# One turn bank and two gate banks in both attentions of a third block, with the next scores issued between the two heads' transposes

### What does this kernel compute?

```python
# MLA, for each head and each block of 128 queries
s = einsum('bqhd,bkhd->bhqk', qi, k) * scale
s = where(kpos <= qpos, s, NEG)
p = softmax(s); o = einsum('bhqk,bkhd->bqhd', p, v)
# NSA: three branches, gated
o = g[..., 0, :] * o_c + g[..., 1, :] * o_s + g[..., 2, :] * o_w
# both attentions, merged
merged = sigmoid(g_mla_merge) * y_mla + sigmoid(g_nsa_merge) * y_nsa
```

### Which lines change?

Both attentions of the third block turn into bank 6 alone. The gate tiles made along them alternate between banks 0 and 1. A turn now waits for the copy of the turn before it, where it waited for the copy of the one before that. In these two attentions the scores of step s + 2 stand between the turn of head 0 and the turn of head 1. The wait of the second turn for the evacuation of the earlier gate tile in bank 1 falls away. The first two blocks' attentions, which turn one tile a step, keep their order.

```diff
-            b = i % {"gate_b0": 2, "gate_b1": 2, "gate_mla1": 1, "gate_nsa1": 1}.get(name, 4)
+            b = i % {"gate_b0": 2, "gate_b1": 2, "gate_mla1": 2, "gate_nsa1": 2}.get(name, 4)
...
         def turn_bank(which, s, j):
-            return ps[6] if which < DEPTH else ps[(6, 1)[(turns(which, s) + j) % 2]]
+            return ps[6]
...
                     i, bk = turns(which, s) + j, turn_bank(which, s, j)
-                    in_turn = 1 if diff else 2
-                    if i >= in_turn:
-                        pe.wait_ge(sem("pT_made"), TURNS[which] + i - in_turn + 1)
+                    if i >= 1:
+                        pe.wait_ge(sem("pT_made"), TURNS[which] + i)
                     pe.wait_ge(*c.next("att_made"))
                     if which == DEPTH and i == 0:
                         pe.wait_ge(sem("heads_made"), 16)
-                    if which >= DEPTH and i == 1:
-                        pe.wait_ge(*evacuated(ST["gate_mla0" if which == DEPTH else "gate_nsa0"][1] + 1))
...
                 for s in range(len(steps)):
-                    for j in range(1 if diff else 2):
-                        turn(s, j)
+                    turn(s, 0)
                     if s + 2 < len(steps):
                         scores(s + 2)
+                    if not diff:
+                        turn(s, 1)
                     for at in plan[s]:
                         piece(*at)
                     if s >= 1:
```

### What did one profiled run look like?

One profiled execution on the slowest core, in us unless ns is written; L12 is line 12 of the kernel. 1 busy time (PEld: TensorE's weight loads), 2 busy tenths in 40 slices (PEclk: granted clock), 3 DMA queues, 4 the chain that ended last, 5 costly groups with the idle time before them and its releaser, 6 DMA issues.

```text
span 2550.5 us, 30124 instructions
## 1 busy us (share of the span) xinstructions
PE 2510.7 (98%) x11883; PEld 2028.4 (80%) x11883; DVE 1410.6 (55%) x1960; ACT 928.2 (36%) x1346; POOL 63.1 (2%) x75
## 2 busy tenths in 40 slices
PE   8999999999999999999999999999999989999999
PEld 6788888888888877888888888878777557888887
DVE  5556356644556655645664445586654766743433
ACT  5422333322334443123342233445543554422222
POOL 5000000000000000000000000020000000100000
PEclk9999999999999999999999999999999999999999
DMA  4122223434443222222333333223221101232222
GB/s 162 66 83 89 93 99 108 156 133 149 148 149 116 87 83 67 100 86 96 107 135 124 118 110 132 100 85 100 99 99 67 38 30 67 99 99 85 99 97 99
DMA packets 38132, 258.76 MB, mean 101 GB/s; under 512 B 4224, under 2 KB 4480, under 8 KB 7680
## 3 DMA queue, kind: packets, MB, share of 16 engines
q1 hardware_dynamic: 32832, 226.92, 26.1%
q10 hardware_dynamic: 5152, 30.20, 3.3%
q0 software_dynamic: 32, 0.00, 0.0%
HBM read 255.01 MB, written 2.10 MB: 101 GB/s over the span
## 4 chain that ended last, share of the span: by engine, by line
PE 91%; DVE 5%; ACT 2%; issue 1%; DMA 0%; DVEq 0%; ACTq 0%; SPq 0%
PE ps L1957 64%; PE ps L1981 9%; PE ps L2005 5%; PE ps L2183 5%; PE ps L2125 2%; PE ps L2167 1%; PE ps L2146 1%; DVE w_lo L1106 1%; DVE small L1281 1%; PE ps L2403 1%; ACT pads L649 1%; PE ps L2419 1%; DVE pads L1320 1%; PE ps L2223 1%; DVE ps L1279 0%
## 5 line engine op out<-in xcount | busy, mean ns | idle before, releaser
L1106 DVE TENSOR_TENSOR w_lo<-raw,w_hi 128x2048 fp32r<-128x2048 f32 x209 | 479.8, 2296 | 322.6 <-ACT w_hi L558 272.0
L1957 PE MATMUL ps<-a_hi,w_hi 128*128 128x512 f32 x1408 | 550.5, 391 | 1.9 <-DVE qt L1346 1.6
L1957 PE MATMUL ps<-a_lo,w_hi 128*128 128x512 f32 x1408 | 547.9, 389 | 0.0
L1957 PE MATMUL ps<-a_hi,w_lo 128*128 128x512 f32 x1408 | 547.9, 389 | 0.0
L558 ACT ACTIVATE w_hi<-raw 128x2048 fp32r<-128x2048 f32 (+1 forms) x199 | 378.3, 1901 | 408.7 <-PE ps L1957 340.0
L1957 PEld LDWEIGHTS ps<-a_hi,w_hi 128*128 128x128 f32 x1408 | 264.3, 188 | 58.7 <-DVE qt L1346 2.0
L1957 PEld LDWEIGHTS ps<-a_lo,w_hi 128*128 128x128 f32 x1408 | 264.3, 188 | 55.6 <-issue 1.0
L1957 PEld LDWEIGHTS ps<-a_hi,w_lo 128*128 128x128 f32 x1408 | 264.3, 188 | 54.9
L1957 PE MATMUL ps<-f_hi,w_hi 128*128 128x512 f32 x708 | 275.5, 389 | 1.2 <-DVE w_lo L1106 1.2
L1957 PE MATMUL ps<-f_hi,w_lo 128*128 128x512 f32 x708 | 275.4, 389 | 0.0
L1957 PE MATMUL ps<-f_lo,w_hi 128*128 128x512 f32 x708 | 275.4, 389 | 0.0
(11 more groups left out here) (370 smaller groups left out, 3540.5 us busy)
## 6 DMA issues: line engine op xcount, KB each, us to landing
raw<-weights SPq DMA_DIRECT2D x209, 1024.0 KB, 4.9
ada_w<-ada ACTq DMA_DIRECT2D x24, 1024.0 KB, 4.9
h<-x_t SPq DMA_DIRECT2D x4, 512.0 KB, 6.5
merged<-cmp_w SPq DMA_DIRECT2D x2, 1024.0 KB, 5.9
out<-h SPq DMA_DIRECT2D x8, 256.0 KB, 2.0
raw<-weights SPq DMA_DIRECT2D x4, 256.0 KB, 5.3
kt<-c_row ACTq DMA_DIRECT2D x2, 512.0 KB, 3.5
pads<-p_t ACTq DMA_DIRECT2D x2, 512.0 KB, 4.1
```

The costliest lines, as they stand in the source:

```text
L1106: dve.tensor_tensor(w_lo[n % 2][:, w], raw[n % 2][:, w], w_hi[n % 2][:, w].bitcast(F32), ALU.subtract)\
L1957: ins = pe.matmul(dst, a[i], b[j], start=done == 0, stop=done == total - 1)
```

### What were the times without the change?

| what | us |
|---|---|
| time, median of 3 runs | 2551.19 |
| time of the profiled execution | 2552.56 |
| span of the profiled execution | 2550.5 |
| TensorE (PE) busy in it | 2510.7 (98%) |
| VectorE (DVE) busy | 1410.6 (55%) |
| ScalarE (ACT) busy | 928.2 (36%) |
| PE busy in 1820 to 1880, inside the MLA attention | 59.14 of 60.00 |
| PE busy in 2000 to 2060, inside the NSA attention | 52.34 of 60.00 |
| PE busy in 2060 to 2120, up to the end of NSA | 53.06 of 60.00 |

### What did the forecast say?

TensorE was taken to bound MLA, and to be nearly balanced with the VectorE-ScalarE loop in NSA. From 2551.2 us, minus 3 for the gate's waits, plus 2 for the tie, it forecast 2550 us, range 2543.5 to 2557.5.

### Faster or slower?

The kernel now needs 0.54% more time.

The kernel with the change took 2565.36 us, the median of 5 runs (2564.24 to 2567.44), against 2551.19 us before (5 runs, 2550.85 to 2552.39): a ratio of 1.0054, 95% interval 1.0043 to 1.0065. It is slower by some 14 us. The profiled execution took 2567.44 us, its span is 2565.6 us, 15.1 us over that of before.

What follows compares the result with a forecast made beforehand.

Steps and rivals of the forecast that it cites:

- Where the bound lies: In MLA TensorE bounds, busy 59.14 of 60 us; in NSA TensorE is short of work in many steps.
- the loop between VectorE and ScalarE: In NSA, weighing, maxima, exponentials and weighing again; turns of successive steps start 4.22 us apart; the change leaves it.
- The gate's waits are removed: Waits for the single gate bank go: 3.8 us in NSA, 0.7 us in MLA; about 3 us credited.
- The scores cover the copy where ScalarE is free: Between the two turns, 1.13 us of scores stand against half of 0.87 us of copy.
- The new tie: Head 1's turn needs head 0's copy of the same step; in NSA TensorE waits about 2 us; 2 us charged overall.
- the loop's period gives most of this back: In NSA most of the tie's stall is regained, since TensorE waited at the next turn before.
- The rival for slower: Stall of about 2 us not given back in some five of 36 NSA steps: about 2558 us; chance of slower 0.24.

### Why was the prediction wrong?

It forecast 2550 us, within 2543.5 to 2557.5, with 51 in 100 for no change; measured were 2565.36 us. The main cause of the slowdown is the one bank for turned probabilities. With the new order and one gate bank, the kernel took 2548.66 us with two turn banks and 2566.47 us with one: 17.8 us for that bank alone. Of the rest of the change, the new order gave 3.1 us (2551.79 to 2548.66) and the second gate bank 1.1 us (2566.47 to 2565.36), the latter no more than the spread of the runs.

- *Where the bound lies.* Right for NSA, where PE and the loop between VectorE and ScalarE are nearly balanced. For MLA the prediction said that PE is the bound and counted only what could be won there. MLA lost 4.9 us, in which three turns waited for a copy (2.9 us together) and PE was busy 2.9 us longer with the same matmuls: a stage whose other engines have slack has it only as long as its buffers let them use it.
- *The gate's waits are removed, at most 4.5 us, some 3 us credited.* They went (3.8 us in NSA, 0.7 us in MLA, none after), but the bank that removed them was worth about 1 us. With one turn bank and one gate bank the profile has no wait for the gate either, since PE comes to the gate's pieces late.
- *The scores cover the copy where ScalarE is free.* Right: in 30 of the 52 steps head 1 was turned without a wait for a copy, and with one bank and the scores behind both turns the kernel took 2624.57 us. That the new order also gains with two turn banks, 3.1 us, the prediction did not say; the near 3 us that it credited were those of the gate's waits.
- *The new tie, charged 2 us.* This is the step that failed: the one turn bank, with the tie that it brings, measured 17.8 us. The tie was described as it came: the copy of head 0 stands behind the next step's exponentials, and PE waits for it with pieces and application behind it. It was then held that "the loop's period gives most of this back, since TensorE waited at the next turn before". The profile after has 23 waits for copies, 23.4 us, the longest 3.03 us. What was given back are the waits for the weighing and for the gate, so all waits in the two attentions grew from 16.2 to 24.4 us only. That is still 8.2 us net and not 2, and PE was busy longer besides.
- *What the charge left out.* First, the weight splits of 1.9 us on ScalarE, which stood between a turn and its copy four times: waits of 1.61, 2.31, 1.94 and 3.03 us. With the splits ahead of the exponentials the kernel took 2562.81 us, so moving them gave back some 3 us. Second, PE's own pace: the same 11883 matmuls were busy for 2517.1 us instead of 2510.7 us. Around three of these waits the granted clock fell; it was 0.50 from 2090 to 2098, so 1.2 GHz instead of 2.4 GHz, right behind the wait of 3.03 us. Not all of it is the clock: in MLA, PE was busy 79.09 us before and 81.99 us after, and 80.42 us in the kernel with one turn bank and one gate bank, where the granted clock stayed at 1.00 through MLA. These 6.4 us and the 8.2 us of waits are 14.6 of the 15.1 us between the spans.
- *The rival for slower.* It named this mechanism and gave it 2 us in five of the 36 steps of NSA, 2558 us. It stopped 7 us short. Its 10 us are near the 10.7 us that NSA lost, but in part by luck: these came from 20 waits of 0.15 to 3.03 us, less what was given back, and from the longer busy time, not from five stalls of 2 us. The 4.9 us of MLA were not in it.

Why the loop didn't give it back, as the order of the programs suggests: with two banks PE could turn both heads, go on with pieces and the application of the step before, and leave both copies to ScalarE, which could be late by most of a step. With one bank turn, copy, turn, copy run in turns, and each engine stops in the middle of its program for the other. That it is the bank, and not only where ScalarE makes the copy, shows in the kernel that put head 0's copy ahead of the exponentials: the waits for copies fell to 9.8 us, but ScalarE waited 90.7 us for turns instead of 60.1 us, the exponentials came later, and the time stayed at 2565.71 us.

The Trainium skill, page "Perfetto Trace Analysis", section "Optimizing Tensor Performance", says that independent groups of matmuls should rotate through different PSUM banks, so that the evacuation of one overlaps the matmuls of the next. The traces agree: 2548.66 us with the turns rotating through two banks, 2566.47 us with one.

What stays open: a copy of head 0 by an engine other than ScalarE was not tried on the chip, so how much of the 17.8 us is ScalarE's load and how much the alternation itself isn't settled. Nor is it known what each fall of the clock cost, nor why PE is busy longer where the clock did not fall.

### What carries over to other kernels?

A second buffer between two engines that both work through long programs in order can be worth what the programs hold between fill and drain, and not only the latency of one copy (here a copy of 0.49 us was waited for up to 3.03 us); before it is given away, look in the trace for what stands ahead of the drain on its engine, the rare long instruction above all. When a wait is said to be "given back" later, check that the next wait it is to replace is large enough: here 6.0 us of waits for the weighing could not pay for 23.4 us. Bundled changes are best taken apart by one bank or one order at a time: here the order alone was the gain.

### What was not expected of the hardware?

The granted clock of PE fell after waits inside stretches in which it was busy on the whole. Windows after: us, PE busy, PEld busy, DVE, ACT, POOL, then the granted clock, DMA share, GB/s.

```profile
2036.00:2040.00 4.00, 2.41 (x15) 1.04 (x13) 3.05 (x13) 2.61 (x5) 0.00 (x0) 1.00 0.00 0
2040.00:2045.00 5.00, 4.65 (x25) 2.54 (x25) 4.80 (x8) 2.41 (x8) 0.00 (x0) 0.66 0.00 0
2084.00:2090.00 6.00, 2.72 (x14) 1.58 (x15) 4.29 (x10) 4.32 (x8) 0.00 (x0) 0.88 0.00 0
2090.00:2098.00 8.00, 8.00 (x37) 5.40 (x36) 4.66 (x7) 3.24 (x10) 0.00 (x0) 0.50 0.39 131
```

PE was busy 2.41 of 4 us and 2.72 of 6 us, and then ran at a lower granted clock, for the whole of the 8 us from 2090 on though it was fully busy there. Behind the wait of 2.31 us at 1997.14 it did not fall, and the kernel with the new order and two turn banks, the fastest of all, had a fall behind a wait of 0.82 us (granted clock 0.60 from 1992 to 1996) and one behind an idle time of 0.81 us (0.74 from 2024 to 2028). The kernel before, with 16.2 us of waits in these stretches, had none. So the length of one wait doesn't tell whether a fall comes.
